# Sample attention with probabilities stationary in four column groups, and its score matmuls in another order

**Profile.** One profiled execution on the slowest core, in us unless ns is written; L12 is line 12 of the kernel. 1 busy time (PEld: TensorE's weight loads), 2 busy tenths in 40 slices (PEclk: granted clock), 3 DMA queues, 4 the chain that ended last, 5 costly groups with the idle time before them and its releaser, 6 DMA issues.

```text
span 674.9 us, 11787 instructions; the slowest of 8 cores (669.1 to 674.9 us)
## 1 busy us (share of the span) xinstructions
PE 612.1 (91%) x4940; PEld 410.1 (61%) x4948; DVE 381.2 (56%) x675; ACT 292.4 (43%) x396; POOL 128.7 (19%) x152
## 2 busy tenths in 40 slices
PE   0689999999999999999799899797799999999993
PEld 0354457754554555446456564556788888889892
DVE  2553424216453332221688999578477777865665
ACT  3244240221122221110556752245688988477741
POOL 1100001001000005000344564102122223620004
PEclk9979999999999999999899999899699999999997
DMA  8993711546347577202900012146575553254201
GB/s 252 344 309 90 261 43 52 165 145 222 133 157 243 197 219 261 84 1 93 325 21 1 1 41 87 62 125 201 197 273 193 189 182 126 68 192 148 111 2 63
DMA packets 20683, 99.22 MB, mean 147 GB/s; under 512 B 3024, under 2 KB 4112, under 8 KB 12952
## 3 DMA queue, kind: packets, MB, share of 16 engines
q1 hardware_dynamic: 20632, 98.48, 43.6%
HBM read 88.26 MB, written 10.21 MB: 146 GB/s over the span
## 4 chain that ended last, share of the span: by engine, by line
PE 70%; DVE 11%; ACT 7%; DMA 6%; issue 4%; POOL 1%; SPq 1%; DVEq 0%; POOLq 0%; ACTq 0%
PE ps L1608 12%; PE ps L1606 12%; PE ps L1966 10%; PE ps L2000 7%; DMA work<-x_all 3%; PE ps L1890 3%; PE ps L1564 3%; PE ps L1539 3%; PE ps L1581 2%; PE ps L1783 2%; PE ps L1578 2%; ACT work L822 2%; DVE work L1226 2%; PE ps L1807 2%; DVE work L1247 2%
## 5 line engine op out<-in xcount | busy, mean ns | idle before, releaser
L1966 PE MATMUL ps<-work 128*128 128x260 f16 (+2 forms) x1296 | 123.9, 257 | 5.7 <-DVE work L1271 5.7
L1966 PEld LDWEIGHTS ps<-work 128*128 128x128 f16 x1296 | 109.2, 100 | 18.3 <-DVE work L1271 6.8
L1606 PE MATMUL ps<-work 128*128 128x512 f16 x384 | 86.6, 381 | 0.0
L1608 PE MATMUL ps<-work 128*128 128x512 f16 x384 | 85.8, 379 | 0.2 <-ACT work L728 0.2
L629 POOL TENSOR_TENSOR work<-work 128x1024 f32<-128x1024 f32 x24 | 50.9, 2122 | 109.5 <-DVE work L1226 109.5
L1247 DVE SCALAR_TENSOR_TENSOR work<-work,scl 128x2048 f16<-128x2048 f32 x22 | 56.7, 2576 | 14.5 <-ACT work L822 14.5
L1606 PEld LDWEIGHTS ps<-work 128*128 128x128 f16 x384 | 37.4, 99 | 42.9 <-issue 0.9
L2000 PE MATMUL ps<-work 128*128 128x132 f16 (+2 forms) x792 | 62.7, 238 | 0.7 <-DVE work L1427 0.5
L1608 PEld LDWEIGHTS ps<-work 128*128 128x128 f16 x384 | 37.3, 98 | 42.4 <-ACT work L728 1.0
L1226 DVE TENSOR_TENSOR_SCAN work<-ps,work 128x512 f32<-128x512 f32 x48 | 57.7, 1243 | 5.9 <-ACT ps L798 5.9
L2000 PEld LDWEIGHTS ps<-work 128*128 128x128 f16 x792 | 56.2, 98 | 5.5 <-DVE work L1427 1.0
(11 more groups left out here) (215 smaller groups left out, 888.6 us busy)
## 6 DMA issues: line engine op xcount, KB each, us to landing
work<-w_ada SPq DMA_DIRECT2D x24, 1024.0 KB, 7.1
work<-w_gu SPq DMA_DIRECT2D x22, 1024.0 KB, 5.2
work<-w_down SPq DMA_DIRECT2D x8, 1408.0 KB, 9.7
work<-x_all SPq DMA_DIRECT2D x16, 512.0 KB, 11.0
work<-w_in SPq DMA_DIRECT2D x3, 2048.0 KB, 17.0
kt_out<-work SPq DMA_DIRECT2D x4, 1024.0 KB, 13.1
v_out<-work SPq DMA_DIRECT2D x4, 1024.0 KB, 15.1
work<-w_o SPq DMA_DIRECT2D x1, 4096.0 KB, 17.1
```

Source lines behind the costliest of these rows:

```text
L1606: mm = pe.matmul(ps[:, bank, 0:BLK if b else TS], w[:, wh, k, cols], h[:, k, xh, :], **se)
L1608: mm = pe.matmul(ps[:, bank, :], h[:, k, xh, cols], w[:, wh, k, :], **se)
L1966: mm = pe.matmul(ps[:, 2 * (u % 3) + w, cols], GHL[j % 4][:, wh, w, k, :], H2[:, k, xh, cols], start=(k == 0 and (wh, xh) == (0, 0)), stop ...
```

**Starting point.**

- time, median of 3 (lowest to highest): 677.71 us (677.14 to 678.45)
- profiled execution, its own time: 676.83 us
- its span, slowest core (core 2): 674.9 us
- spans of the 8 cores: 669.1 to 674.9 us
- granted TensorE clock, mean of the cores: 0.974 to 0.981
- busy: PE / PEld / DVE / ACT / POOL: 612.1 / 410.1 / 381.2 / 292.4 / 128.7 us
- share of the chain of waits: PE, DVE, ACT: 70%, 11%, 7%

**Task.**

```python
def stick_breaking_block(q_blk, q_pos, k, v, k_pos):
    z = jnp.einsum("bqhd,bkhd->bhqk", q_blk, k) * SB_SCALE
    mask = k_pos[None, :] < q_pos[:, None]
    log_1mb = jnp.where(mask, jax.nn.log_sigmoid(-z), 0.0)
    log_a = jax.nn.log_sigmoid(z) + lax.cumsum(log_1mb, axis=3, reverse=True) - log_1mb
    a = jnp.where(mask, jnp.exp(log_a), 0.0)
    return jnp.einsum("bhqk,bkhd->bqhd", a, v)

mixed = jnp.concatenate([pool_out, sb.reshape(b, t, SB_WIDTH)], axis=-1)
mix_out = mixed @ w_o[l]
```

**Change tried.**

`sample_scores` issues the four products with cached keys of a group first, heads in the order 0, 2, 1, 3, and the products with new keys and the mask after them. `sample_weigh` takes the probabilities as the stationary operand (32 columns, one column group per head) and 128 columns of values, those of two heads, as the moving one; of each head's 128 output columns 64 are used. The result has tokens in partitions: VectorE copies it to `SOS`, TensorE turns it with two transposes behind the scores of unit 0 (`sample_back`), and VectorE takes each head's part into `MIX` with two copies. `so_set` is now raised behind these.

```diff
+        SOS = w32(R1, 2 * P)
...
             v.wait_ge(so_mm, 1)
-            v.tensor_copy(MIX[:, 4:8, 2 * P:NOWN], ps[:, 3, 128:256].rearrange("p (c t) -> p c t", c=4)[:, :, 0:OWN_S]
-                          ).then_inc(so_set, 1)
+            v.tensor_copy(SOS, ps[:, 3, P:3 * P]).then_inc(sos_set, 1)
...
+            v.wait_ge(so_tr, 1)
+            for e in range(2):
+                r = slice(HD * e, HD * e + HD)
+                own.done(v.tensor_copy(MIX[r, 4:8, 2 * P:NOWN],
+                                       ps[r, 2, 0:256].rearrange("p (c e t) -> p c e t", c=4, e=2)[:, :, e, 0:OWN_S]))
+            own.wait()
+            v.memset(small[:, 8:9], 0.0).then_inc(so_set, 1)
...
-                for i in range(4):
+                for i in (0, 2, 1, 3):
                     h = 4 * g + i
                     r, o = slice(HD * (h % 2), HD * (h % 2) + HD), slice(TS * i, TS * i + TS)
                     pe.matmul(ps[o, 0, 0:PAST], QS[r, h // 2, :], CKT[r, h // 2, :], start=True, stop=True)
+                for i in (0, 2, 1, 3):
+                    h = 4 * g + i
+                    r, o = slice(HD * (h % 2), HD * (h % 2) + HD), slice(TS * i, TS * i + TS)
                     pe.matmul(ps[o, 1, 0:TS], QS[r, h // 2, :], KT[r, h // 2, SEQ:TOK], start=True, stop=False)
                     mm = pe.matmul(ps[o, 1, 0:TS], ident_b[0:TS, 0:TS], smask_b[:, :], start=False, stop=True)
...
-                for h in range(NH):
-                    g, i, hp = h // 4, h % 4, h // 2
-                    r, cols = slice(HD * (h % 2), HD * (h % 2) + HD), slice(HD * h, HD * (h + 1))
+                for g in range(2):
                     for kt in range(5):
-                        if kt < 4:
-                            lhs, rhs = CV[:, kt, cols], SAT[g][:, P * kt + TS * i:P * kt + TS * (i + 1)]
-                        else:
-                            lhs, rhs = V[0:TS, NT, cols], SAT[g][0:TS, 512 + TS * i:512 + TS * (i + 1)]
-                        mm = pe.matmul(ps[r, 3, 128 + TS * hp:128 + TS * (hp + 1)], lhs, rhs, start=(kt == 0),
-                                       stop=(kt == 4))
+                        for i in range(4):
+                            cols = slice(P * (2 * g + i // 2), P * (2 * g + i // 2 + 1))
+                            if kt < 4:
+                                lhs, rhs = SAT[g][:, P * kt + TS * i:P * kt + TS * (i + 1)], CV[:, kt, cols]
+                            else:
+                                lhs, rhs = SAT[g][0:TS, 512 + TS * i:512 + TS * (i + 1)], V[0:TS, NT, cols]
+                            mm = pe.matmul(ps[TS * i:TS * (i + 1), 3, P * (g + 1):P * (g + 2)], lhs, rhs,
+                                           start=(kt == 0), stop=(kt == 4))
                 mm.then_inc(so_mm, 1)
+
+            def sample_back():
+                pe.wait_ge(sos_set, 1)
+                for g in range(2):
+                    mm = pe.transpose(ps[:, 2, P * g:P * (g + 1)], SOS[:, P * g:P * (g + 1)], ident[:, :])
+                mm.then_inc(so_tr, 1)
...
             for m in range(NUN + 4):
                 if m < NUN:
                     scores(m)
-                if m == 1:
+                if m == 0:
+                    sample_back()
+                elif m == 1:
                     spread_gate()
```

More of the change, by code:

```diff
@@ L223, in encoder_step @@
             sem("so_mm"), sem("so_set"))
+        sos_set, so_tr = sem("sos_set"), sem("so_tr")
         wo_in, xr_in, ln_in = sem("wo_in"), sem("xr_in"), sem("ln_in")
```

**Effect.** The kernel after takes 666.23 us (median of 4, 665.52 to 666.66), the kernel before, beside it, 677.42 us. In some executions the cores of one die or of both get a lower clock and take some per cent longer; the times compared in this text are those of the other executions, called undisturbed.

The account below looks back on a forecast made before the run. TensorE was taken to bound the kernel, gapless from first sample scores to first prompt scores. Scores 4.4 plus values 3.2 minus turning back 1.0 gave 6.6 us; with a little kept back, likeliest 671.7 us, range 668.5 to 675.5.

Parts of the forecast that it names:

- the mechanism of overlap: Sample scores and value passes on TensorE: adjacent matmuls in four column groups cost about a quarter of their streaming time.
- Scores: Sample scores: adjacent cached products 1.2 us instead of 3.9, short matmuls 0.4 more; 2.2 us less per group, 4.4 in all.
- Values: Sample value product: 80 passes at 55 ns, 4.4 us in place of 7.60, so 3.2 us less.
- Turning back: Before the second unit's scores: copies and four transposing passes add 1.4 us on TensorE's path; about 1.0 us comes through.
- The strongest way to the other side: Scores and values: column groups do not overlap, value passes cost 9.7 us, scores gain nothing; 680.8 us, slower given 0.05.

**Why the prediction was wrong.**

The direction was right, and so was the mechanism of overlap; the size was not, because a cost of the lower clock was left out: by the ratio of 0.9831 the kernel became 11.4 us faster (medians 677.42 and 666.23 us, measured side by side), where 6 were forecast. The main cause of the gain is that matmuls in different column groups of TensorE overlap once they stand next to each other in the program; the same passes do not while neighbours use the same group. This brought shorter scores, shorter value passes, and a clock that no longer falls during and behind them. The three are measured over the stretch from the first sample scores to the first partial sums of the output projection: in the mean of the 8 cores it took 66.5 us before and 54.7 after.

**Scores: forecast 4.4 us, measured 5.2.** The sample scores are computed in two groups of four heads, each with a long product over the cached keys and short ones over the new keys. The prediction took the four cached products of a group to cost 1.2 us when adjacent, and the short ones 0.4 more than they did. They cost 0.99 us for all four, which is what one cost before (0.97), and the short ones 1.03 us, 0.3 more. With this reordering alone the kernel was 4.7 us faster than before (ratio 0.993, interval 0.9892 to 0.9968), and the profile showed 5.2 in the stretch. It reaches the end because TensorE has no gap there.

**Values: forecast 3.2 us, measured 3.7 at equal clock; the passes were priced too high.** The prediction put the 80 passes of the new value product at 55 ns each, between a quarter of the streaming time and 62 ns seen elsewhere at 256 columns. But that 62 ns was itself a quarter of streaming 256 columns, and so was no bound for 128. They cost 34 ns (2.72 us for 80). With the same passes issued head by head, so that ten in a row use one column group, they cost 132 ns (10.57 us): 3.9 times as much. Against the old form at full clock, 6.46 us for 80 passes, the gain is 3.7 us.

The Trainium skill, page "TensorEngine Tiling (Array Packing)", section "Key Properties", says that different tiles of the array can load weights and multiply at the same time. The trace agrees, by this factor of 3.9 for four column groups. The same page, section "When to Use Tiling", advises swapping the two operands for a short moving one and then using column tiles. Here the swap was a small part of it: with the old operands and only the two heads of a pair taking turns, the 80 passes took 3.29 us, and the kernel 670.29 us in its one undisturbed execution, where the new values alone gave 669.91. The old form was slow because the ten passes of a head, two for each of its five matmuls, went in a row to one column half. These ten also add to the same places of PSUM, and no run takes the two apart. For the scores the trace of the kernel before speaks for the column group: the short product of a head, in the column group of the cached one but in another PSUM bank, begins 0.88 us after it, when its 1.04 us are nearly over (core 2):

```profile
278.11 1.04 PE L1672 MATMUL ps<-work 64*32 64x512 f32 x2
278.99 0.22 PE L1673 MATMUL ps<-work 64*32 64x32 f32 x2
```

**The clock: the step that failed.** The prediction compared 7.60 us of passes with a forecast at full speed and took the prompt scores behind them, 2.01 us, as a cost that stays. It had no term for the clock. But on every core the granted clock fell to 0.50, 1.2 of 2.4 GHz, during the passes, and was still there through the prompt scores. At full clock, from a kernel that ran the old passes in two halves with a projection between them, 80 passes take 6.46 us and the way from the first prompt scores to the first scan 3.8 us; before, they took 8.0 and 5.2 in the mean over the cores. That is 1.5 and 1.4, together 2.9 us, that went away with the slow passes and that the sum did not have. The five cores of the kernel with the two halves that kept the full clock ran the whole stretch in 63.4 to 63.8 us, against 66.5 before. The slower clock was in the profile ahead of the prediction: identical work, four score passes of 512 columns, took 2.01 us there and 1.06 a little later (core 2, chain):

```profile
339.13 1.06 PE ps L1783 x4
```

**Turning back: forecast 1.0 us lost, measured nothing in the stretch.** The new value product leaves its result with tokens in partitions; it is copied, turned by TensorE and copied again before prompt attention may start its second unit. The prediction put 1.4 us of this on TensorE's path. The kernel in which only the two heads of a pair took turns in the old product has no such step, and it also runs at full clock there. In it the second unit's scores start 1.60 us behind the first ones, and in the kernel after 2.48 us: 0.9 us of delay. Core 2 of either, first the one with turns, then the kernel after:

```profile
316.48 1.13 PE L1783 MATMUL ps<-work 64*128 64x512 f32 x4
318.08 1.13 PE L1783 MATMUL ps<-work 64*128 64x512 f32 x4
```

```profile
312.11 1.13 PE L1801 MATMUL ps<-work 64*128 64x512 f32 x4
314.59 1.13 PE L1801 MATMUL ps<-work 64*128 64x512 f32 x4 [0.59 <-DVE small L1222]
```

The first scans take 4.94 us in place of 4.69, and nothing more is left: from the first prompt scores to the first scan both kernels take 3.8 us, and from there to the partial sums 16.9. The copy of the result runs on VectorE beside the first prompt scores. The prediction counted four transposing passes; the trace shows two, which end 0.38 us after they begin. The two kernels differ in more than the turning back, and no run changed it alone.

The terms of the stretch: 5.2 (scores) + 3.7 (overlap of values) + 2.9 (clock) = 11.8 us. Forecast were 4.4 + 3.2 - 1.0 = 6.6. Of the 5.2 us between, 2.9 are the clock, 1.0 the turning back, 0.8 the scores and 0.5 the value passes.

The strongest way to the other side, no overlap with 64 rows or 128 columns, did not happen: the cached products have 64 rows and the value passes 128 columns, and both overlapped four at a time.

What stays open: what exactly brings the clock down. It fell during 80 old passes in a row on all 8 cores. With a projection between the two halves it fell behind the first 40 on one core, and at the end of the second 40 on that core again and on two others. It did not fall during 10.6 us of the 128-column passes head by head, nor during 3.3 us of the old passes taking turns. Transfers are neither needed nor enough: on one core it fell at a DMA share of 0.00 to 0.04, and through the 128-column passes it stayed at 1.00 at a share of 1.18. The Trainium skill, page "TensorE: Matmul & The Clock Gate", section "What's actually happening", says that the clock follows how busy TensorE has been. The trace qualifies this: in the stretch where it fell, the profile showed TensorE busy for 2.00 of every 2.00 us.

**What to carry to other kernels.**

Order small matmuls so that neighbours use different column groups, before changing operands or layouts: reordering the old passes alone gave 3.29 us for what took 7.60, or 6.46 at full clock. Before a stretch is priced from its rows, read the granted clock of it and of what follows, and compare with the same line elsewhere; a slow stretch of small matmuls can also make the next stage slow. When a price is interpolated between two shapes, check first whether both are the same limit at different sizes: here 89 ns at 384 columns and 62 ns at 256 were both a quarter of the streaming time, and at 128 columns it was 34 ns.

**What the runs showed of the hardware.**

- TensorE shown busy all the time (2.00 of 2.00 us) is no protection from the lower clock: it fell to 0.50 in the kernel before, during 80 passes of 64 stationary and 32 moving columns. The moment differed from core to core: the stretch from the values to the first scan took 12.1 to 13.9 us before, and 6.5 on every core after.
- Four products with 64 rows each, two on the upper and two on the lower half of the array and all into one PSUM bank at different partitions, took 0.99 us together, as one of them does.
- Reordering can move a fall of the clock instead of removing it: with the old passes in two halves the first prompt scores ran in 1.06 us on core 5 and in 2.01 us on core 0 of the same execution.
